# VectorE adds eight chunks of squares up to one ahead of the ones-matmul of an RMSNorm

**Profile.** One profiled execution on the slowest core, in us unless ns is written; L12 is line 12 of the kernel. 1 busy time (PEld: TensorE's weight loads), 2 busy tenths in 40 slices (PEclk: granted clock), 3 DMA queues, 4 the chain that ended last, 5 costly groups with the idle time before them and its releaser, 6 DMA issues.

```text
span 1421.9 us, 21541 instructions; the slowest of 8 cores (1417.3 to 1421.9 us)
## 1 busy us (share of the span) xinstructions
PE 1379.4 (97%) x7948; PEld 736.0 (52%) x7948; DVE 567.2 (40%) x1021; ACT 375.2 (26%) x719; POOL 44.4 (3%) x86
## 2 busy tenths in 40 slices
PE   4899999999999999999999999999999999999996
PEld 1355555555555555555555555555555555555553
DVE  2523522234222267876562246532432224322266
ACT  4631021100111134444334545421001110011232
POOL 0000000000000000000001111000000000000000
PEclk9999999999999999999999999999999999999998
DMA  8822072210712203003614787311131130311023
GB/s 211 187 35 47 15 134 47 43 31 1 148 30 50 41 17 60 17 1 60 120 30 76 137 141 133 74 23 30 31 60 30 30 54 7 59 30 31 0 103 150
DMA packets 21428, 89.75 MB, mean 63 GB/s; under 512 B 3792, under 2 KB 6992, under 8 KB 15440
## 3 DMA queue, kind: packets, MB, share of 16 engines
q0 software_dynamic: 13600, 66.20, 26.8%
q1 hardware_dynamic: 7152, 22.12, 4.6%
q10 hardware_dynamic: 576, 0.07, 0.0%
HBM read 142.97 MB, written 11.60 MB: 109 GB/s over the span
## 4 chain that ended last, share of the span: by engine, by line
PE 90%; DVE 3%; DMA 3%; issue 2%; ACT 2%; DVEq 0%; SPq 0%; ACTq 0%; POOLq 0%
PE ps L423 84%; PE ps L409 2%; DMA wsl<-wts 2%; DVE hT L795 1%; PE ps L516 1%; PE ps L527 1%; DMA xT<-x 1%; DVE xT L795 1%; PE ps L508 1%; PE ps L452 0%; PE ps L558 0%; PE ps L540 0%; DVE Z L929 0%; DVE xT L816 0%; ACT rstd L622 0%
## 5 line engine op out<-in xcount | busy, mean ns | idle before, releaser
L423 PE MATMUL ps<-hT,wsl 128*128 128x440 bf16 (+1 forms) x4800 | 899.0, 348 | 11.8 <-DVE hT L795 11.0
L423 PEld LDWEIGHTS ps<-hT,wsl 128*128 128x128 bf16 x4800 | 468.1, 98 | 429.5 <-issue 23.5
L423 PE MATMUL ps<-U,wsl 128*128 128x440 bf16 (+1 forms) x2080 | 385.6, 347 | 0.0
L861 DVE TENSOR_TENSOR U<-ps,sg 128x440 bf16<-128x440 f32 (+1 forms) x220 | 133.9, 611 | 482.2 <-PE ps L423 479.3
L423 PEld LDWEIGHTS ps<-U,wsl 128*128 128x128 bf16 x2080 | 203.4, 98 | 178.9
L654 ACT ACTIVATE sg<-ps 128x440 f32<-128x440 f32 (+1 forms) x220 | 116.7, 533 | 600.4 <-PE ps L423 593.7
L816 DVE SCALAR_TENSOR_TENSOR xT<-ps,xT 128x440 f32<-128x440 f32 (+1 forms) x240 | 143.6, 609 | 137.1 <-PE ps L423 136.4
L795 DVE SCALAR_TENSOR_TENSOR hT<-xT,gains_sb,rstd 128x440 bf16<-128x440 f32 (+1 forms) x160 | 95.2, 665 | 79.8 <-ACT rstd L624 79.8
L607 ACT ACTIVATE sq<-xT 128x880 bf16<-128x880 f32 (+1 forms) x100 | 89.1, 923 | 100.4 <-DVE xT L816 56.5
L409 PE MATMUL ps<-sq,ones 128*128 128x440 bf16 (+2 forms) x208 | 44.9, 351 | 18.2 <-ACT sq L607 17.8
L1045 POOL DMA_DIRECT2D wsl<-wts x47 | 24.9, 531 | 1102.0 <-PE ps L423 1042.5
(11 more groups left out here) (64 smaller groups left out, 317.3 us busy)
## 6 DMA issues: line engine op xcount, KB each, us to landing
wsl<-wts POOLq DMA_DIRECT2D x43, 1024.0 KB, 8.9
Z<-ck POOLq DMA_DIRECT2D x16, 512.0 KB, 5.7
Z<-cv POOLq DMA_DIRECT2D x16, 512.0 KB, 8.2
xT<-x SPq DMA_DIRECT2D x16, 440.0 KB, 12.2
y<-xT SPq DMA_DIRECT2D x8, 880.0 KB, 3.5
wsl<-wts POOLq DMA_DIRECT2D x4, 768.0 KB, 7.4
xT<-x SPq DMA_DIRECT2D x4, 416.0 KB, 8.7
y<-xT SPq DMA_DIRECT2D x2, 832.0 KB, 3.5
```

What stands on the lines that cost most here:

```text
L423: ins = t.matmul(b[:, 0:n], lhsT=wsl[blk % 4][:, k * 512 + col:k * 512 + col + 128], rhs=rhs[:, k, C0[s]:C0[s] + n], start=(k == 0), stop= ...
L861: v.tensor_tensor(out=U[:, jl, c0:c0 + n], in0=bank(key)[:, 0:n], in1=sg[sgs.index.get(key, 0)][:, 0:n], op=ALU.mult).then_inc(*dve_out.ma ...
```

**Old kernel.**

| what | value |
|---|---|
| time, median of 3 | 1423.11 us |
| profiled execution: its time / span of its slowest core | 1423.46 us / 1421.9 us |
| TensorE busy (share, matmuls) | 1379.4 us (97%, 7948) |
| VectorE busy | 567.2 us (40%) |
| ScalarE busy | 375.2 us (26%) |
| granted TensorE clock of that core | 0.996 |
| TensorE's share of the chain that ended last | 90% |

**Task.**

```python
def _rms(x, g):
    xf = x.astype(jnp.float32)
    y = xf * lax.rsqrt(jnp.mean(xf * xf, axis=-1, keepdims=True) + EPS)
    return (y * g.astype(jnp.float32)).astype(x.dtype)

def _layer(x, ...):                                   # x: (tokens, 1024)
    x = _swiglu_half(x, g_ffn1, w_ffn1_in, w_ffn1_out)            # _rms inside
    z = _rms(x, g_mix) @ w_mix_in                                 # pool and conv groups
    ...
    x = x + jnp.concatenate([p, cb * yc], axis=-1) @ w_mix_out
    x = _cross_attn(x, g_xq, w_xq, w_xo, mem_k, mem_v)            # _rms inside
    return _swiglu_half(x, g_ffn2, w_ffn2_in, w_ffn2_out)         # _rms inside
# y = _rms(x, g_final)
```

**Modification.** Behind the second unit of the next slice VectorE gets a step "fold": in place and in bf16 it adds chunks 2, 3 to 0, 1 and 6, 7 to 4, 5, then 4, 5 to 0, 1, then 1 to 0. One ones-matmul reads the single chunk left. The norms at the start of FFN 1, the one of the memory and the final one of the last slice keep eight matmuls. The fold of a stage's last slice stands behind its squares; for the mixing norm the sum moves behind one more unit, and the list that spreads the small attention steps counts a norm as 1 instead of 8.

```diff
--- before.py
+++ after.py
@@ -65,9 +65,13 @@
     for i, s in enumerate(order):
         for o in range(8):
             yield (name, s, o)
+            if o == 1 and i:
+                yield ("fold", nxt, order[i - 1])
             if o == 3 and i:
                 yield ("nrm", nxt, order[i - 1])
         yield ("sq", nxt, s)
+        if (nxt, s) == (nxt, order[-1]) and nxt != "fin":
+            yield ("fold", nxt, s)
 
 
 def ffn_steps(f):
@@ -108,9 +112,9 @@
         for i in range(4):
             yield ("cc", s, i)
             yield ("ch", s, i)
+            yield ("pa", s, i)
             if (s, i) == (0, 0):
                 yield ("nrm", "mi", 4)
-            yield ("pa", s, i)
             yield ("cb", s, i)
             if s == 1:
 
@@ -147,7 +151,7 @@
     while at < last:
         body.extend(dense[at])
         at += 1
-    cost = {"xq": 8, "xo": 8, "sc": 4, "av": 6, "nrm": 8, "sq": 0}
+    cost = {"xq": 8, "xo": 8, "sc": 4, "av": 6, "nrm": 1, "sq": 0, "fold": 0}
     total = sum(cost[x[0]] for x in body)
     n = run = 0
     for step in body:
@@ -348,6 +352,7 @@
     act_out = Tally(sem("act_psum_out"))
     dve_out = Tally(sem("dve_psum_out"))
     sq_made = Tally(sem("act_square_done"))
+    folded = Tally(sem("dve_squares_added"))
     act_ln = Tally(sem("act_ln_done"))
     rstd_made = Tally(sem("act_rstd_done"))
     h_made = Tally(sem("dve_norm_done"))
@@ -368,7 +373,7 @@
     kv_st = Tally(sem("dma_kv_out"), 16)
     st_st = Tally(sem("dma_states_out"), 16)
     y_st = Tally(sem("dma_y_out"), 16)
-    tallies = [group, act_out, dve_out, sq_made, act_ln, rstd_made, h_made, act_copy, dve_step, mixed, const_made, kv_made,
+    tallies = [group, act_out, dve_out, sq_made, folded, act_ln, rstd_made, h_made, act_copy, dve_step, mixed, const_made, kv_made,
                init_in, poolw_in, w0_in, mem_in, st_in, kv_st, st_st, y_st] + w_in + list(x_in.values()) + k_in + v_in
 
     banks, rstds, sgs = Slots(), Slots(), Slots()
@@ -408,6 +413,17 @@
                     pe.wait_ge(sq_made, key + (k // 2,))
                 ins = t.matmul(b[:, 0:n], lhsT=ones1[:], rhs=sq[:, k, 0:n], start=(k == 0), stop=(k == 7))
             ins.then_inc(*group.mark(("nrm",) + key))
+
+        def folded_sum(key, n):
+            b = take(("nrm",) + key, act_ln)
+            pe.wait_ge(folded, key)
+            t.matmul(b[:, 0:n], lhsT=ones1[:], rhs=sq[:, 0, 0:n], start=True, stop=True).then_inc(*group.mark(("nrm",) + key))
+
+        def norm_sum(stage, s):
+            if stage == "f1" or (stage, s) == ("fin", ORDER_B[-1]):
+                ones_sum((stage, s), NS[s])
+            else:
+                folded_sum((stage, s), NS[s])
 
         def unit(key, freed_by, blk, col, rhs, s, normed=None, n_k=8):
 
@@ -457,7 +473,7 @@
         def ffn(f):
             for step in ffn_steps(f):
                 if step[0] == "nrm":
-                    ones_sum(step[1:], NS[step[2]])
+                    norm_sum(*step[1:])
                 elif step[0] == "kvn":
                     ones_sum(("kv",), 256)
                 elif step[0] == "xk":
@@ -797,6 +813,20 @@
                 if k % 2:
                     ins.then_inc(*h_made.mark(key + (k // 2,)))
 
+        def fold_squares(stage, s):
+
+            key = (stage, s)
+            n = NS[s]
+            for to, of, q in ((0, 2, 1), (4, 6, 3)):
+                dve.wait_ge(sq_made, key + (q,))
+                v.tensor_tensor(out=sq[:, to:to + 2, 0:n], in0=sq[:, to:to + 2, 0:n], in1=sq[:, of:of + 2, 0:n],
+                                op=ALU.add).then_inc(*dve_step.mark(("fold", stage, s, q)))
+            dve.wait_ge(dve_step, ("fold", stage, s, 3))
+            v.tensor_tensor(out=sq[:, 0:2, 0:n], in0=sq[:, 0:2, 0:n], in1=sq[:, 4:6, 0:n],
+                            op=ALU.add).then_inc(*dve_step.mark(("fold", stage, s, 4)))
+            dve.wait_ge(dve_step, ("fold", stage, s, 4))
+            v.tensor_tensor(out=sq[:, 0, 0:n], in0=sq[:, 0, 0:n], in1=sq[:, 1, 0:n], op=ALU.add).then_inc(*folded.mark(key))
+
         def memory_norm():
             r = rstd_of(("kv", 3))
             dve.wait_ge(rstd_made, ("kv",))
@@ -828,6 +858,8 @@
             for step in ffn_steps(f):
                 if step[0] == "nrm":
                     norm_apply(*step[1:])
+                elif step[0] == "fold":
+                    fold_squares(*step[1:])
                 elif step[0] == "kvn":
                     memory_norm()
                 elif step[0] == "xk":
@@ -982,6 +1014,8 @@
                 kind, s, i = step
                 if kind == "nrm" and s != "mi":
                     norm_apply(*step[1:])
+                elif kind == "fold":
+                    fold_squares(*step[1:])
                 elif kind == "scale":
                     norm_apply("mi", 4, (i,))
                 elif kind == "ch":
```

**Forecast.** TensorE, busy for 97% of the span, was taken to bound the kernel. Gains of 16 x 1.1 us + 3 x 0.3 us, written as 18 us, gave 1405 us, with 1398 to 1419 us in 8 of 10 cases.

**Effect.** Change in run time: -0.91%.

The kernel takes 1410.18 us after the change, against 1422.82 us for the kernel before, timed on the same chip: a ratio of 0.9909, with a 95% interval of 0.9891 to 0.9926. That is 12.6 us faster. 18 us were forecast; the 1410.18 us lie inside the forecast range. Times here are medians over all runs; one run of four with the change (1485.53 us), one without the fold and one with the early table load were slow, with one die at a lower clock, and over the fast runs alone, by which the ratios go, these three medians are 1409.86, 1400.97 and 1408.34 us.

What follows compares the result with a forecast made beforehand.

Steps and rivals of the forecast that it cites:

- 133 matmuls at 0.187 us make 24.9 us: On TensorE, 19 of 26 sums of squares lose seven of eight matmuls: 24.9 us leave its path.
- An add of 880 bf16 elements was put at the price of a 440-element f32 add, and a fold at 2.3 us: On VectorE, at two elements per cycle: about 0.56 us per 880-element add, about 2.3 us per fold with two internal waits.
- The way to a slower kernel, adds at one element per cycle: VectorE's loop takes 13.9 us against 13.5 us before, TensorE waits at nearly every sum: about 1428 us; chance of slower 0.08.
- The loop through root, eight normalizations, six adds and fold: Once per slice, sum to next sum: 12.3 us, against TensorE's own 12.2 us, so VectorE nearly keeps up.
- the 0.1 to 0.4 us forecast: At each of the 16 inner sums, the part of the gain given back because VectorE only nearly keeps up.
- 16 inner sums at 1.1 us each: Inner sums of the four output stages: each gains 1.1 us after giving back 0.1 to 0.4 us.
- Three last slices at 0.3 us each: Last slice of three output stages: most of 1.3 us given back, as fold and squares trail the adds; 0.3 us gained each.

**Why the prediction was right in direction and too large in size.**

**The main cause.** The kernel is faster because TensorE, busy for 97% of the span, has 133 matmuls less to do, and it keeps little more than half of their worth because VectorE's fold lies on the loop from one sum of squares to the next. With the fold left out and the lone matmul kept, the kernel took 1401.1 us, 22 us less than before; with the fold it takes 1410.2 us, 12.6 us less. So the fold costs 9 us of the 22. Some 2 us more are lost without any fold, 0.9 us of it in attention and 0.7 us at a wait for ScalarE.

**133 matmuls at 0.187 us make 24.9 us: right within 2%.** (Three of the 19 sums are of 416 columns.) Without the fold the period from sum to sum in an output stage is 12.07 us, against 13.38 us before: the 1.3 us of seven matmuls come back whole at each inner sum.

**An add of 880 bf16 elements was put at the price of a 440-element f32 add, and a fold at 2.3 us: right.** It takes 0.61 us, and a fold 2.35 us from its first add's start to its last one's end. The way to a slower kernel, adds at one element per cycle, did not occur.

**The loop through root, eight normalizations, six adds and fold was put at 12.3 us against TensorE's 12.2 us: right where the loop has only these parts.** It measured 12.40 us at the ordinary inner sums of the FFN 1 and mixing output stages: 1.82 us from the sum to the first normalization, 4.71 us of normalizations, 3.38 us of adds, 2.35 us of fold, 0.14 us to the next sum, each within 0.15 us of its forecast. The sum starts 0.32 us late, within the 0.1 to 0.4 us forecast. The first sum of a stage has no such loop ahead of it; where it was late too, by 0.2 to 0.4 us, its fold stood behind the add of the second unit (in FFN 1 that add started at 498.01 us, the fold at 498.55, the sum at 500.95). That it is a loop of VectorE, and no fixed price of a lone matmul behind a wait, shows in the run that left out the last add and took two matmuls: TensorE had more to do, and the period fell to 12.26 us.

**16 inner sums at 1.1 us each: this step failed, the term was mis-sized.** (With the last slices the terms make 18.5 us; 18 us was written.) The loop was taken as the same at all of them. By the starts of TensorE's matmuls, medians of the cores, the inner sums of the four output stages gave 2.6 us (FFN 1), 3.9 us (mixing), 3.7 us (attention: 170.12 - 165.16 = 5.0 us less the 1.2 us of its last sum) and 2.3 us (FFN 2): 12.6 us, or 0.8 us per sum. Three things are missing in the reckoning:

- *ScalarE's table load.* In the two FFN output stages the root of the first sum waits for a load of 1.28 us, which stood in the trace before as well and cost nothing, as the loop was slack. Now the second sum comes 13.6 and 13.8 us after the first, later than the 13.3 and 13.4 us before: folding it was a loss. With the load moved ahead of the stage both periods fell to 12.7 us, and the way from the first folded sum to the last by 1.8 us. (The Trainium skill, "ScalarE: Activation LUTs", section "What ACT_TABLE_LOAD costs", states about 1283 ns for the load and a drain of about 1380 ns on top; the trace shows 1.28 us and, as the root starts 0.02 us behind it, no such drain here.)
- *A pause of VectorE inside two folds.* At the same two sums VectorE stands still for 0.46 us between two adds of the fold, 0.4 us longer than elsewhere; that leaves about 0.35 us of each period beyond the table load. It comes at fixed places of VectorE's list, 128 instructions or a multiple of it apart. In a run whose list was eight instructions shorter ahead of FFN 2 the pause missed the fold there, and the period fell from 13.79 to 13.44 us.
- *The small attention steps.* The change counts a norm as 1 instead of 8 where it spreads these steps, and two of them now wait 0.7 and 0.4 us for VectorE. With the 8 put back the waits are gone, and the best cores do attention 1.0 us faster; the time stayed at 1410.5 us, as in the profiled execution other cores waited up to 2.6 us for loads of cached values.

**Three last slices at 0.3 us each: right in sum, 1.1 us, by luck.** The last mixing sum lost 0.7 us together with the stage behind it (147.41 to 148.13 us): squares and fold both trail VectorE's adds there, as forecast, and the sum started 1.5 us late. Put back to eight matmuls, it changed the time by nothing (1411.0 us, 0.991 of the kernel before, as with the change). The last sum of the mixing output gained 0.6 us, since TensorE's next step waits for ScalarE's copy of a query unit, which the eight matmuls had covered; without any fold it gained the same. The last attention sum gained its full 1.2 us, as it has four more units ahead of it.

**Open:** what VectorE does in its pauses, and why loads of cached values came late on some cores in some executions.

**What to carry to other kernels.**

Work taken from the bounding engine to an idle one is worth its full price only where the other engine's chain to the next hand-over stays shorter than the time that is left; so add up the whole chain, from sum to sum, with its one-time parts (a table load, the first slice, the last slice), and not the engine's average share. Stop the hand-over where the two sides balance: here a fold to two chunks, with one matmul more on the bounding engine, passed the same stretch 2.7 us faster than the fold to one, some 0.6 us of it by the chance of where VectorE's pauses fell. And a wait in the profile counts from the end of the last matmul, so read the loss from start to start.

**What was not expected of the hardware.**

Eight matmuls were also a cover: with one in their place TensorE reached a wait for ScalarE 0.7 us earlier than the copy it needs (a gap of 0.92 us from the sum to the next step). VectorE pauses for 0.39 to 0.42 us at fixed places of its instruction list: 360 times in seven traces, each time at an instruction whose number, waits counted, is 59 more than a multiple of 128; an edit elsewhere moves the pause into or out of a tight loop, which was worth 0.35 us at one sum. And in one execution in which the best cores went through attention a microsecond faster, a core waited 2.6 us for a load of cached values; before the change the longest such wait in attention was 0.6 us. Whether the faster TensorE is the reason is not shown.
